# Layer 1's keys in two zero-padded copies: full-height score products in a two-layer attention kernel

## The chip, the cores and the metric

The kernel runs on all 8 cores of one Trainium2 chip; every core runs the same program on its own tokens. The metric is device time of the slowest core, in microseconds (us). TensorE multiplies matrices: a product has stationary weights (a load, LDWEIGHTS) and a moving operand (MATMUL), both with up to 128 rows, the rows being the dimension that is summed over. VectorE and ScalarE work element by element, GpSimd (POOL) issues most DMAs and does a few elementwise products, SyncE (SP) issues the other DMAs. Every engine works through its own list in order; semaphores tie the lists together.

## What is computed

Two layers of a transformer trunk run over 16 prompts of 256 tokens and 2 samples of 2048 latent tokens. Layer 0 has two full attentions. Layer 1, which the change touches, has grouped-query attention with 16 query heads, 2 key heads of 64 dimensions and a learned sink in the softmax:

```python
q, k, v = jnp.split(h @ w_in, SPLIT_O, axis=-1)      # 16 heads, 2, 2 of 64
q = apply_rope(q, cos_c, sin_c)                      # latent tokens only
k = apply_rope(k, cos_c, sin_c)
sk = sink.reshape(N_KV_C, N_HEADS_C // N_KV_C)
# prompt:  dense attention within each prompt
# latent:  keys within +-128 tokens and 512 cached context keys, one softmax
o = softmax_attend(q, k, v, HEAD_DIM ** -0.5, bias, sink=sk)
```

Each layer ends in a gated feed-forward part (up products, a width-3 convolution over tokens on the gate, SiLU, down product).

## The kernel before

Each core has two prompts (512 tokens, TP) and 514 latent queries (512 of its own and one on each side; layer 1 reads 770 key tokens around them). All activations lie with features on the 128 partitions and tokens along the free dimension.

**Heads on the partitions.** The queries are stored as 8 pairs m of heads: partitions 0 to 63 of `QcP[:, m]` and `QcS[:, m]` hold head m, which reads key head 0, and partitions 64 to 127 hold head m + 8, which reads key head 1. The keys lie the same way: key head 0 on partitions 0 to 63 and key head 1 on 64 to 127 of `KcP` (the prompt's), `KcS` (latent window, 7 tiles of 110 tokens) and `KcX` (512 cached tokens). A score tile (L807) is thus two products, `half` 0 and 1, each with 64 rows, from different partitions and to different PSUM banks.

**Attention.** `pair_attention` takes a list of units. A unit is a head pair and a chunk of queries; it has score tiles. For tile t TensorE computes the scores, then whatever `fill[0]` puts there, and then the product with the values of tile t - 2 (PV, L795). ScalarE takes the exponential of each score tile (L846). VectorE multiplies those of the window with a band mask (L886) and evacuates the unit's sums (L899, L900; with ScalarE's L826, L827 in filled units, or L902, L908 otherwise). The reciprocal is VectorE's (L872) in filled units and ScalarE's (L833, L835) in the prompt's. L865 scales the output, on GpSimd for the windowed units and on VectorE for the prompt's.

**Order of layer 1.** (1) TensorE projects the prompt's keys, queries and values (L1748, L1738); `p1_vector` sets constants and copies keys, values and odd query pairs out of PSUM. (2) The rotary part, `s1_tensor`, `s1_scalar`, `s1_vector`: two key tiles of 385 tokens, then 16 query tiles of 257. For each TensorE projects (L1806) and swaps halves (L1079), ScalarE copies (L1074), and VectorE does L1848, L1849 and L1851, the last writing `KcS` or `QcS`. (3) The prompt's attention, 8 units of 2 score tiles with four products of 256 columns each. (4) The windowed attention, 16 units of 9 score tiles: 4 of cached keys with 257 columns and 5 of the window with 110, 220, 257, 183 and 73 columns, in this or the opposite order. A unit's sums have a single pair of banks, so the first PV of a unit waits for the evacuation of the one before. Written out by hand into this attention is the prompt's other work: from tile 7 on the output product (L1916) and the norm (until tile 40), and from tile 45 (`FF0`, the start of unit 5) on the up products (L1937) with their convolution:

```python
for jj, what, part in {0: [(j + 1, 0, 0)], 1: [(j + 1, 0, 1)], 2: [(j, 1, 0), (j, 1, 1)], 4: [(j + 2, 0, 0)],
                       5: [(j + 2, 0, 1)], 7: [(j + 1, 1, 0)], 8: [(j + 1, 1, 1)]}.get(ti, ()):
```

Here `what` 0 is a gate chunk (bank 6) and 1 a value chunk (bank 7), in parts of four 512-column products. The gate bank is free again when VectorE's L1952 and L1959 have added the outer taps to what ScalarE's L1946 took from it; the value bank when L1977 has multiplied. After the windowed attention come the down product and the rest of the latent tokens' layer.

Of the kernel before, what the change touches and what calls it, by code (L numbers as in the profile page):

```python
# [7 lines left out]
F32 = mybir.dt.float32  # L8
BF16 = mybir.dt.bfloat16
# [6 lines left out]
TP = 512  # L16
# [152 lines left out]
def build_program():  # L169
# [44 lines left out]
    with st:  # L214
# [1486 lines left out]
        KcP = mem.alloc("KcP", [TP], BF16)  # L1701
        VcP = mem.alloc("VcP", [4, 192], BF16)
        kf = mem.alloc("kf1", [TP], F32)
        vf = mem.alloc("vf1", [4, 128], F32)
        QcS = mem.alloc("QcS", [8, TQ1], BF16)
        KcS = mem.alloc("KcS", [NK1T * K1T], BF16)
        VcS = mem.alloc("VcS", [NK1T, 192], BF16)
        KcX = mem.alloc("KcX", [NCTX], BF16)
# [11 lines left out]
        G.dma_start(out=KcX[:], in_=d_cck).then_inc(ld_ctx1.sem, ld_ctx1.dma())  # L1720
# [39 lines left out]
        def p1_vector():  # L1760
            V.memset(VcP[:, :, 64:128], 1.0)
            V.memset(VcX[:, :, 64:128], 1.0)
            V.tensor_copy(VcS[0:K1T, :, 64:128], cst("validk1")[0:K1T].unsqueeze(2).broadcast_to([K1T, NK1T, 64])
                          ).then_inc(c_t.sem, c_t.one())
            V.wait_ge(pk.empty, pk.done)
            V.tensor_copy(KcP[:], kf[:]).then_inc(c_k.sem, c_k.one())
            V.wait_ge(pv.empty, pv.done)
            V.tensor_copy(VcP[:].rearrange("p t (b d) -> p t b d", d=64)[:, :, 0:3:2, :],
                          vf[:].rearrange("p t (k d) -> p t k d", k=2)).then_inc(c_v.sem, c_v.one())
            for m in range(1, 8, 2):  # L1770
                V.wait_ge(pq[m].full, pq[m].at)
                V.tensor_copy(QcP[:, m, :], banks[pq[m].b]).then_inc(pq[m].empty, 1)
# [16 lines left out]
        tiles = [(1024, K1OFF + a, b - a, KcS[:, a:b]) for a, b in kcs]  # L1789
# [52 lines left out]
        def s1_vector():  # L1842
            V.wait_ge(ld_tab1.sem, 16)
            for i, (c0, o, n, out) in enumerate(tiles):
                t = turns[i]
                q, w1, w2 = temps()
                V.wait_ge(t.hp.full, t.hp.at)
                V.tensor_tensor(w2[:, 0:n], banks[t.hp.b][:, 0:n], tab1[:, 1, o:o + n], ALU.mult).then_inc(t.hp.empty, 1)  # L1848
                V.tensor_tensor(w1[:, 0:n], qgf[t.r % 2][:, 0:n], tab1[:, 0, o:o + n], ALU.mult).then_inc(own_dve.sem, own_dve.one())  # L1849
                V.wait_ge(own_dve.sem, own_dve.n)  # L1850
                V.tensor_tensor(out, w1[:, 0:n], w2[:, 0:n], ALU.add).then_inc(rp_done.sem, rp_done.one())  # L1851
                tt_last[q] = t2_last[0] = (rp_done.sem, rp_done.n)
# [9 lines left out]
        units = prompt_units(8, lambda m, half, a, b: QcP[64 * half:64 * half + 64, m, a:b],  # L1862
                             lambda m, half, a, b: KcP[64 * half:64 * half + 64, a:b],
                             lambda m, t, half: VcP[:, t, 64 * half:64 * half + 128], SC_C, lambda m: OTp[:, m, :],
                             lambda m: [(pq[m].empty, pq[m].done), (c_k.sem, 1), (c_v.sem, 1)], lambda m: (m, m + 8))
        pair_attention(units, True)
        mem.free("QcP", "KcP", "VcP")
        units = []
        for m in range(8):
            for a, b in qcs:  # L1870
                tl = [(128, [(half, KcX[64 * half:64 * half + 64, t * 128:(t + 1) * 128], QcS[64 * half:64 * half + 64, m, a:b], 0, b - a)
                             for half in range(2)], 0, b - a, None) for t in range(4)]
                vs = [(VcX, t, 128) for t in range(4)]
                for j in range(NK1T):
                    lo, hi = max(a, K1T * j - 256), min(b, K1T * j + K1T)
                    if lo < hi:
                        tl.append((K1T, [(half, KcS[64 * half:64 * half + 64, j * K1T:(j + 1) * K1T], QcS[64 * half:64 * half + 64, m, lo:hi],
                                          lo - a, hi - a) for half in range(2)], lo - a, hi - a, band[0:K1T, j, lo:hi]))
                        vs.append((VcS, j, K1T))
# [367 lines left out]
```

## Time and profile before

| | |
|---|---|
| median of 3 runs | 1433.67 us (1432.08 to 1434.69) |
| span of the profiled execution, slowest core (7) | 1431.3 us |
| spans of all cores | 1426.3 to 1431.3 us |
| time that the runs have over that span | 0.8 to 3.4 us, 2.4 at the median |
| layer 1's rotary part | 969 to 1001.5 us |
| its prompt attention | 1001.5 to 1029.5 us |
| its windowed attention | 1029.5 to about 1227 us |

The profile gives no time for the profiled execution other than this span, from its first to its last instruction, so the working is made on the span and carried over to the median. Times in the rows are counted from the span's start, on core 7. In a timeline, neighbouring instructions of one kind are one row with their count; a row's duration runs from the first start to the last end. A product's end is modelled and includes the time that its last column takes through the array, so the pace of TensorE is read from start to start. The weight loads are an engine of their own (PEld) and overlap with products.

### The profile page before, as it was taken

The numbers are of one execution on the slowest core, as the hardware profiler recorded it, in microseconds if no ns is written. First come the engines' busy times: TensorE is split into PE (matmuls) and PEld (weight loads), VectorE is DVE, ScalarE is ACT, GpSimd is POOL, SyncE is SP. The second block draws the span as 40 slices with busy tenths as digits, with TensorE's granted clock in tenths as the row PEclk, the third lists the DMA queues.
The fourth block names the chain that finished last, engine by engine and source line by source line (L and its number), as shares of the span: only waits on it lengthen the run. The fifth ranks groups of instructions, "written<-read, shape, count | busy, mean of one in ns | idle before, by whom it ended". The sixth has DMA issues, their size and how long they took to land.

```text
span 1431.3 us, 24900 instructions; the slowest of 8 cores (1426.3 to 1431.3 us)
## 1 busy us (share of the span) xinstructions
PE 1219.0 (85%) x7479; PEld 612.4 (43%) x7479; DVE 720.9 (50%) x1247; ACT 794.4 (56%) x1310; POOL 108.7 (8%) x183
## 2 busy tenths in 40 slices
PE   2745677769999888879999999989597999898995
PEld 1323344322223333335555555546242444547852
DVE  0435565555322333357656641156856888436742
ACT  2534456758999988756333321162767666334521
POOL 1040010000000000010111000000001111101100
PEclk8776888879999999989999999999787999999998
DMA  9995432214000000093888634470020555717911
GB/s 179 205 175 102 104 46 74 89 33 93 1 1 1 1 1 1 1 153 60 144 144 147 104 65 73 81 140 2 1 41 16 91 91 96 124 33 147 155 25 59
DMA packets 31756, 110.92 MB, mean 77 GB/s; under 512 B 5072, under 2 KB 8560, under 8 KB 30352
## 3 DMA queue, kind: packets, MB, share of 16 engines
q0 software_dynamic: 22736, 86.29, 36.4%
q1 hardware_dynamic: 8896, 23.02, 5.2%
q8 instruction: 72, 1.18, 0.3%
q14 instruction: 52, 0.43, 0.1%
HBM read 188.44 MB, written 5.83 MB: 136 GB/s over the span
## 4 chain that ended last, share of the span: by engine, by line
PE 72%; DVE 9%; issue 7%; DMA 6%; ACT 4%; POOL 1%; DVEq 0%; ACTq 0%; SPq 0%; POOLq 0%
PE ps L1568 18%; PE ps L795 11%; PE ps L1648 11%; PE ps L807 11%; PE ps L1937 6%; PE ps L1108 4%; DMA wkv<-w_kv 3%; PE ps L1022 3%; DMA xTs<-xc 2%; PE ps L423 2%; PE ps L1748 1%; PE ps L1916 1%; DMA wm<-w_mod 1%; DVE ot L900 1%; POOL sqw L549 1%
## 5 line engine op out<-in xcount | busy, mean ns | idle before, releaser
L846 ACT ACTIVATE pt<-ps 128x772 bf16<-128x772 f32 (+7 forms) x496 | 349.5, 741 | 99.1 <-PE ps L807 91.9
L1568 PE MATMUL ps<-h2s,wup 128*128 128x387 bf16 (+3 forms) x1408 | 199.9, 301 | 4.4 <-DMA wup<-w_up_r 2.6
L1568 PEld LDWEIGHTS ps<-h2s,wup 128*128 128x128 bf16 x1408 | 136.1, 98 | 61.8 <-issue 5.4
L1583 ACT ACTIVATE ct<-ps,consts 128x386 f32<-128x386 f32 (+2 forms) x110 | 71.3, 649 | 148.9 <-PE ps L1568 122.6
L896 DVE COPY rt<-ps 64x386 f32<-64x386 f32 (+1 forms) x24 | 14.5, 605 | 197.0 <-PE ps L795 197.0
L1608 DVE SCALAR_TENSOR_TENSOR ct<-ps,consts,ct 128x256 f32<-128x256 f32 (+3 forms) x110 | 65.0, 591 | 79.1 <-ACT ct L1583 79.0
L1648 PE MATMUL ps<-actT,wdn 128*128 128x386 bf16 (+1 forms) x528 | 99.3, 343 | 0.0
L1937 PE MATMUL ps<-h2p,wup 128*128 128x512 bf16 x352 | 92.9, 394 | 2.9 <-DVE ct L1959 2.9
L807 PE MATMUL ps<-QbT,KbT 96*128 96x386 bf16 x320 | 77.9, 324 | 14.8 <-issue 9.7
L993 DVE SCALAR_TENSOR_TENSOR xTs<-ps,mod,xTs 128x386 f32<-128x386 f32 (+2 forms) x56 | 33.4, 600 | 109.6 <-PE ps L1648 84.1
L416 ACT ACTIVATE sqr<-xTs 128x386 bf16<-128x386 f32 (+2 forms) x56 | 28.1, 509 | 108.1 <-DVE xTs L993 108.1
L1568 PE MATMUL ps<-h2p,wup 128*128 128x512 bf16 x352 | 80.7, 385 | 0.9 <-ACT rs L432 0.9
L795 PE MATMUL ps<-pt,Va 128*128 128x386 bf16 x320 | 80.2, 332 | 0.0
L795 PE MATMUL ps<-pt,Vb 128*128 128x386 bf16 x320 | 78.7, 327 | 0.5 <-ACT pt L846 0.5
L1481 POOL DMA_DIRECT2D wup<-w_up_r x66 | 35.7, 542 | 561.4 <-DVE OTs L865 269.5
L423 PE MATMUL ps<-sqr,onesb 128*128 128x512 bf16 (+3 forms) x120 | 43.3, 371 | 39.5 <-ACT sqr L416 38.3
L1611 DVE SCALAR_TENSOR_TENSOR ct<-ps,consts,ct 128x256 f32<-128x256 f32 (+3 forms) x110 | 65.1, 591 | 12.2 <-DVE ct L1608 0.9
L872 DVE RECIPROCAL rt<-rt 128x386 f32<-128x386 f32 (+1 forms) x32 | 69.2, 2161 | 2.9 <-DVE rt L906 2.8
L1648 PEld LDWEIGHTS ps<-actT,wdn 128*128 128x128 bf16 x528 | 51.2, 97 | 44.4
L416 ACT ACTIVATE sqr<-xTp 128x512 bf16<-128x512 f32 x40 | 24.2, 624 | 80.1 <-DVE xTp L993 72.5
L807 PE MATMUL ps<-QaT,KaT 64*128 64x386 bf16 x320 | 54.1, 328 | 6.1 <-ACT pt L846 1.6
L1588 ACT ACTIVATE ct<-ct 128x386 f32<-128x386 f32 (+2 forms) x110 | 54.1, 492 | 7.0 <-DVE ct L1611 6.9
(242 smaller groups left out, 1837.6 us busy)
## 6 DMA issues: line engine op xcount, KB each, us to landing
wup<-w_up_r POOLq DMA_DIRECT2D x66, 512.0 KB, 6.0
wmx<-w_mod POOLq DMA_DIRECT2D x24, 512.0 KB, 7.5
wm<-w_mod POOLq DMA_DIRECT2D x19, 512.0 KB, 7.8
wdn<-w_down_r POOLq DMA_DIRECT2D x8, 704.0 KB, 7.3
wdx<-w_down_r POOLq DMA_DIRECT2D x8, 704.0 KB, 14.2
woute<-w_out_e POOLq DMA_DIRECT2D x2, 2048.0 KB, 20.1
xTs<-xc SPq DMA_DIRECT2D x2, 1544.0 KB, 26.0
w<-w_mod POOLq DMA_DIRECT2D x5, 512.0 KB, 28.2
```

The source lines that it names most:

```text
L423: T.matmul(banks[N.h.b][:, 0:N.n], onesb[:], sqr[g % 4][:, 0:N.n], start=(c == 0), stop=(c == 7)).then_inc(n_mm.sem, n_mm.one())
L795: ins = T.matmul(banks[un["acc"][half].b][:, c0:c1], v_, pt[(un["t0"] + tt) % 6][:nk, half, c0:c1], start=first, stop=last_)
L807: ins = T.matmul(banks[h.b + half][:nk, c0:c1], k_, q_, start=True, stop=True)
L846: A.activation(pt[t % 6][:nk, :, a:b], ps[:nk, h.b:h.b + 2, a:b], AF.Exp, scale=un["scale"]).then_inc(h.empty, 1)
L872: V.reciprocal(r_[:, 0:w], r_[:, 0:w]).then_inc(hp_rl.sem, hp_rl.one())
L1108: ins = T.matmul(banks[h.b][0:rows, 0:n], w[:, kc, c0:c0 + rows], hsrc[:, kc, hoff:hoff + n], start=(kc == 0), stop=(kc == 7))
L1568: ins = T.matmul(banks[h.b][:, 0:c1 - c0], wup[q % 4][:, kc, w0:w0 + 128], U["h"][:, kc, c0:c1], start=(kc == 0), stop=(kc == 7))
L1583: A.activation(ct[i % 4][:, 0:v1 - v0], banks[hg.b][:, s_:s_ + v1 - v0], AF.Identity, bias=cb[:, jj:jj + 1], scale=cw[:, jj, 1:2]).then_in ...
L1608: V.scalar_tensor_tensor(c_[:, :, lo:n], lg, cw[:, jj, 0:1], c_[:, :, lo:n], ALU.mult, ALU.add).then_inc(own_dve.sem, own_dve.one())
L1611: V.scalar_tensor_tensor(c_[:, :, 0:hi], rg, cw[:, jj, 2:3], c_[:, :, 0:hi], ALU.mult, ALU.add).then_inc(ff_c2.sem, ff_c2.one())
L1648: ins = T.matmul(banks[h.b][:, 0:ch["n"]], w[:, jj, :], ch["act"][:, jj, ch["off"]:ch["off"] + ch["n"]], start=(jj == 0), stop=(jj == NJ - 1))
L1937: ins = T.matmul(banks[h.b], wup[q % 4][:, kc, 128 * what:128 * what + 128], h2p[:, kc, :], start=(kc == 0), stop=(kc == 7))
```

## The change

`KcP`, `KcS` and `KcX` get a second copy. Copy 0 has key head 0 on partitions 0 to 63 and zeros on the others; copy 1 has zeros on partitions 0 to 63 and key head 1 on the others. A score product then takes copy `half` with all 128 rows and the whole query pair `QcP[:, m]` or `QcS[:, m]`; the zero rows remove the other head. Six memsets write the zeros, on VectorE in `p1_vector`. The prompt keys are copied and the latent keys written in two operations of 64 partitions, and the cached keys are loaded by two DMAs. To make room, the float32 copies `kf` and `vf` of the prompt's keys and values use two buffers of the feed-forward part (`ct[0]`, `ct[1]`); ScalarE, which writes these next, therefore waits for the two stores of the new keys and values after the prompt's attention.

```diff
--- before.py
+++ after.py
@@ -1698,14 +1698,14 @@
         h1p = mem.alloc("h1p", [8, TP], BF16)
         h1s = mem.alloc("h1s", [8, TS], BF16)
         QcP = mem.alloc("QcP", [8, TP], BF16)
-        KcP = mem.alloc("KcP", [TP], BF16)
+        KcP = mem.alloc("KcP", [2, TP], BF16)
         VcP = mem.alloc("VcP", [4, 192], BF16)
-        kf = mem.alloc("kf1", [TP], F32)
-        vf = mem.alloc("vf1", [4, 128], F32)
+        kf = ct[0]
+        vf = ct[1][:].rearrange("p (t d) -> p t d", t=4)
         QcS = mem.alloc("QcS", [8, TQ1], BF16)
-        KcS = mem.alloc("KcS", [NK1T * K1T], BF16)
+        KcS = mem.alloc("KcS", [2, NK1T * K1T], BF16)
         VcS = mem.alloc("VcS", [NK1T, 192], BF16)
-        KcX = mem.alloc("KcX", [NCTX], BF16)
+        KcX = mem.alloc("KcX", [2, NCTX], BF16)
         VcX = mem.alloc("VcX", [4, 192], BF16)
         tab1 = mem.alloc("tab1", [2, TS], F32)
         qgf = [mem.alloc("qg1%d" % i, [385], F32) for i in range(2)]
@@ -1717,7 +1717,8 @@
         for e in (Y, G):
             e.wait_ge(ff0.full, ff0.at)
         Y.dma_start(out=tab1[:], in_=d_ropeA[:, :, 0:TS]).then_inc(ld_tab1.sem, ld_tab1.dma())
-        G.dma_start(out=KcX[:], in_=d_cck).then_inc(ld_ctx1.sem, ld_ctx1.dma())
+        for b in range(2):
+            G.dma_start(out=KcX[64 * b:64 * b + 64, b, :], in_=d_cck[64 * b:64 * b + 64, :]).then_inc(ld_ctx1.sem, ld_ctx1.dma())
         for b in range(2):
             G.dma_start(out=VcX[:, :, 128 * b:128 * b + 64], in_=d_ccv[:, :, 64 * b:64 * b + 64]).then_inc(ld_ctx1.sem, ld_ctx1.dma())
         G.dma_start(out=wouto[:], in_=d_wouto).then_inc(ld_wouto.sem, ld_wouto.dma())
@@ -1760,10 +1761,14 @@
         def p1_vector():
             V.memset(VcP[:, :, 64:128], 1.0)
             V.memset(VcX[:, :, 64:128], 1.0)
+            for t_ in (KcP, KcS, KcX):
+                V.memset(t_[64:128, 0, :], 0.0)
+                V.memset(t_[0:64, 1, :], 0.0)
             V.tensor_copy(VcS[0:K1T, :, 64:128], cst("validk1")[0:K1T].unsqueeze(2).broadcast_to([K1T, NK1T, 64])
                           ).then_inc(c_t.sem, c_t.one())
             V.wait_ge(pk.empty, pk.done)
-            V.tensor_copy(KcP[:], kf[:]).then_inc(c_k.sem, c_k.one())
+            V.tensor_copy(KcP[0:64, 0, :], kf[0:64, :])
+            V.tensor_copy(KcP[64:128, 1, :], kf[64:128, :]).then_inc(c_k.sem, c_k.one())
             V.wait_ge(pv.empty, pv.done)
             V.tensor_copy(VcP[:].rearrange("p t (b d) -> p t b d", d=64)[:, :, 0:3:2, :],
                           vf[:].rearrange("p t (k d) -> p t k d", k=2)).then_inc(c_v.sem, c_v.one())
@@ -1786,7 +1791,7 @@
         kcs = [(0, 385), (385, 770)]
         qcs = [(0, 257), (257, 514)]
         turns = []
-        tiles = [(1024, K1OFF + a, b - a, KcS[:, a:b]) for a, b in kcs]
+        tiles = [(1024, K1OFF + a, b - a, [KcS[64 * i:64 * i + 64, i, a:b] for i in range(2)]) for a, b in kcs]
         tiles += [(128 * m, Q1OFF + a, b - a, QcS[:, m, a:b]) for m in range(8) for a, b in qcs]
         sv, nsv = [], 0
         for i in range(len(tiles)):
@@ -1848,7 +1853,11 @@
                 V.tensor_tensor(w2[:, 0:n], banks[t.hp.b][:, 0:n], tab1[:, 1, o:o + n], ALU.mult).then_inc(t.hp.empty, 1)
                 V.tensor_tensor(w1[:, 0:n], qgf[t.r % 2][:, 0:n], tab1[:, 0, o:o + n], ALU.mult).then_inc(own_dve.sem, own_dve.one())
                 V.wait_ge(own_dve.sem, own_dve.n)
-                V.tensor_tensor(out, w1[:, 0:n], w2[:, 0:n], ALU.add).then_inc(rp_done.sem, rp_done.one())
+                if i < len(kcs):
+                    V.tensor_tensor(out[0], w1[0:64, 0:n], w2[0:64, 0:n], ALU.add)
+                    V.tensor_tensor(out[1], w1[64:128, 0:n], w2[64:128, 0:n], ALU.add).then_inc(rp_done.sem, rp_done.one())
+                else:
+                    V.tensor_tensor(out, w1[:, 0:n], w2[:, 0:n], ALU.add).then_inc(rp_done.sem, rp_done.one())
                 tt_last[q] = t2_last[0] = (rp_done.sem, rp_done.n)
 
         s1_tensor()
@@ -1859,22 +1868,23 @@
 
         OTp = mem.alloc("OTp1", [8, TP], BF16)
         OTs = mem.alloc("OTs1", [8, TQ1], BF16)
-        units = prompt_units(8, lambda m, half, a, b: QcP[64 * half:64 * half + 64, m, a:b],
-                             lambda m, half, a, b: KcP[64 * half:64 * half + 64, a:b],
+        units = prompt_units(8, lambda m, half, a, b: QcP[:, m, a:b],
+                             lambda m, half, a, b: KcP[:, half, a:b],
                              lambda m, t, half: VcP[:, t, 64 * half:64 * half + 128], SC_C, lambda m: OTp[:, m, :],
                              lambda m: [(pq[m].empty, pq[m].done), (c_k.sem, 1), (c_v.sem, 1)], lambda m: (m, m + 8))
         pair_attention(units, True)
+        A.wait_ge(st_new.sem, st_new.n)
         mem.free("QcP", "KcP", "VcP")
         units = []
         for m in range(8):
             for a, b in qcs:
-                tl = [(128, [(half, KcX[64 * half:64 * half + 64, t * 128:(t + 1) * 128], QcS[64 * half:64 * half + 64, m, a:b], 0, b - a)
+                tl = [(128, [(half, KcX[:, half, t * 128:(t + 1) * 128], QcS[:, m, a:b], 0, b - a)
                              for half in range(2)], 0, b - a, None) for t in range(4)]
                 vs = [(VcX, t, 128) for t in range(4)]
                 for j in range(NK1T):
                     lo, hi = max(a, K1T * j - 256), min(b, K1T * j + K1T)
                     if lo < hi:
-                        tl.append((K1T, [(half, KcS[64 * half:64 * half + 64, j * K1T:(j + 1) * K1T], QcS[64 * half:64 * half + 64, m, lo:hi],
+                        tl.append((K1T, [(half, KcS[:, half, j * K1T:(j + 1) * K1T], QcS[:, m, lo:hi],
                                           lo - a, hi - a) for half in range(2)], lo - a, hi - a, band[0:K1T, j, lo:hi]))
                         vs.append((VcS, j, K1T))
                 pvs = [(i, half, v_[0:nk, t, 64 * half:64 * half + 128], tl[i][2], tl[i][3], i == 0, i == len(tl) - 1)
```

## Rows read from the trace of the kernel before

**Rows 1.** VectorE's timeline, rotary part: start, us, engine, line, operation, shapes, count [idle before <- releaser].

```profile
977.58 0.56 DVE L1848 TENSOR_TENSOR u<-ps,tab 128x385 f32<-128x385 f32 x1 [0.17 <-DVE KcS L1851]
```

**Rows 2.** Stretches: length, busy us (instructions) of PE, PEld, DVE, ACT, POOL, granted clock, DMA share, GB/s.

```profile
1029.50:1050.00 20.50, 12.74 (x59) 4.56 (x58) 10.20 (x18) 9.44 (x19) 1.07 (x2) 0.58 0.38 72
...
1100.00:1150.00 50.00, 49.36 (x293) 21.74 (x290) 42.01 (x69) 33.92 (x66) 9.64 (x13) 1.00 0.52 86
```

**Rows 3.** Timeline, prompt attention and windowed units 0 to 4.

```profile
1019.81 0.69 DVE L865 TENSOR_TENSOR OTp<-ot,rt 128x512 bf16<-128x512 f32 x1 [0.17 <-DVE rt L908]
...
1023.75 0.69 DVE L865 TENSOR_TENSOR OTp<-ot,rt 128x512 bf16<-128x512 f32 x1 [0.17 <-DVE rt L908]
...
1038.27 0.60 PE L795 MATMUL ps<-pt,VcX 128*128 128x257 bf16 x2
...
1039.14 0.61 PE L795 MATMUL ps<-pt,VcX 128*128 128x257 bf16 x2
...
1071.97 0.38 PE L795 MATMUL ps<-pt,VcX 128*128 128x257 bf16 x2 [0.47 <-ACT rt L827]
...
1083.58 0.59 PE L795 MATMUL ps<-pt,VcX 128*128 128x257 bf16 x2 [4.90 <-ACT rt L827]
```

**Rows 4.** Timeline of TensorE and VectorE over one up-product unit.

```profile
1133.81 0.26 PE L795 MATMUL ps<-pt,VcS 110*128 110x110 bf16 x2
...
1134.25 0.49 DVE L899 TENSOR_SCALAR rt<-ps,esink 64x257 f32<-64x257 f32 x1 [1.60 <-PE ps L795]
...
1136.24 0.75 DVE L1959 SCALAR_TENSOR_TENSOR ct<-ps,consts,ct 128x510 f32<-128x510 f32 x1
...
1137.14 1.02 PE L1937 MATMUL ps<-h2p,wup 128*128 128x512 bf16 x4
...
1141.73 0.74 DVE L1959 SCALAR_TENSOR_TENSOR ct<-ps,consts,ct 128x510 f32<-128x510 f32 x1
...
1143.15 1.04 PE L1937 MATMUL ps<-h2p,wup 128*128 128x512 bf16 x4
...
1145.78 0.49 DVE L899 TENSOR_SCALAR rt<-ps,esink 64x257 f32<-64x257 f32 x1 [1.46 <-PE ps L795]
```

**Rows 5.** Timeline of TensorE among the up products: PV (L795), score (L807), up (L1937).

```profile
1104.77 0.39 PE L795 MATMUL ps<-pt,VcX 128*128 128x257 bf16 x2
...
1105.09 0.32 PE L807 MATMUL ps<-QcS,KcS 64*110 64x257 bf16 x2
...
1105.34 0.24 PE L795 MATMUL ps<-pt,VcS 110*128 110x73 bf16 x2
...
1105.75 1.04 PE L1937 MATMUL ps<-h2p,wup 128*128 128x512 bf16 x4
...
1106.62 0.32 PE L795 MATMUL ps<-pt,VcS 110*128 110x183 bf16 x2
...
1106.87 0.26 PE L807 MATMUL ps<-QcS,KcS 64*110 64x110 bf16 x2
...
1107.06 1.04 PE L1937 MATMUL ps<-h2p,wup 128*128 128x512 bf16 x4
...
1108.26 0.28 PE L807 MATMUL ps<-QcS,KcX 64*128 64x257 bf16 x2
...
1108.47 1.04 PE L1937 MATMUL ps<-h2p,wup 128*128 128x512 bf16 x4
```

**Rows 6.** TensorE's timeline in layer 0's second attention, whose scores have 96 rows.

```profile
504.78 0.49 PE L795 MATMUL ps<-pt,Vb 128*128 128x386 bf16 x2
505.11 0.49 PE L807 MATMUL ps<-QbT,KbT 96*128 96x386 bf16 x2
505.44 0.49 PE L795 MATMUL ps<-pt,Vb 128*128 128x386 bf16 x2
```

**Rows 7.** VectorE's timeline ahead of the rotary part.

```profile
960.04 0.27 DVE L1761 MEMSET VcP<- 128x256 bf16 x1
...
975.71 0.56 DVE L1848 TENSOR_TENSOR u<-ps,tab 128x385 f32<-128x385 f32 x1 [5.76 <-PE ps L1079]
```

## The prediction

> **What bounds the kernel now.** I read the stretches by engine first, then TensorE's own timeline in layer 1's attention, then VectorE's against it, and last the part that feeds them. All that the change touches lies between 942 us and 1227 us. It holds four stretches with different limits.
>
> The rotary part, 969 to 1001.5 us: two tiles of keys and sixteen of queries go round TensorE, ScalarE and VectorE. VectorE begins the second tile 0.17 us after its own last write of the first, so its three operations a tile set the pace [rows 1].
>
> The prompt attention, 1001.5 to 1029.5: the same VectorE operation comes back after 3.94 us (1019.81, 1023.75), released by VectorE's own write [rows 3]. VectorE bounds it.
>
> The windowed attention has 16 units of 9 score tiles. Units 0 to 4 run beside the prompt's output product and its norm, units 5 to 15 beside the prompt's up products (L1937). In the latter TensorE is busy 49.4 of 50 us and VectorE 42.0 [rows 2]; one unit takes 11.53 us (1134.25 to 1145.78) [rows 4]. TensorE sets this pace. The question is how much of a shorter TensorE gets through to the period.
>
> **What a pair costs now.** At the granted clock of 1.0 (2.4 GHz) a column costs 0.42 ns: four 512-column products take 0.87 us (1105.75 to 1106.62), 0.217 each [rows 5], and 386 columns cost 0.163 [rows 6]. So two 257-column products are worth 0.219 us. But the PV pair at 1104.77 lasts until 1105.09, 0.32 us: 0.10 us pass before the 64-row pair starts. The 64-row pair then takes not the 0.107 us of one stream but 0.21 us (1108.26 to 1108.47), with 110-column weights 0.25 at 257 columns (1105.09 to 1105.34) and 0.19 at 110 (1106.87 to 1107.06) [rows 5]. Sharing the array buys nothing here: drain and exposed weight load eat it.
>
> **What a 128-row pair will cost.** The nearest rows are layer 0's second attention, whose scores use 96 rows and share nothing: PV pair, score pair, PV pair start at 504.78, 505.11, 505.44, each 0.33 us for 2 x 386 columns. That is the stream alone, with neither drain nor load in it [rows 6]. So I take 0.219 us for 257 columns, 0.188, 0.158, 0.097 and 0.066 for 220, 183, 110 and 73. Against that, 64-row pairs cost 0.10 + 0.21, and 0.10 + 0.25, 0.235, 0.22, 0.19, 0.175 (the middle ones on the line between 0.25 and 0.19). A unit has four tiles of cached keys and five of the window: it saves 4 x 0.09 + 0.13 + 0.15 + 0.16 + 0.19 + 0.21 = 1.20; with the exact starts a little less, I take 1.17 us. Bounds: 0.29 if the 0.10 us stays, 1.2 at most; a loss is possible too (rivals).
>
> The Trainium skill, page "TensorEngine Tiling (Array Packing)", Key Properties, says that changing the tiling mode drains TensorE; by that rule the 0.10 us goes, and the trace agrees with its 0.10 us. The page "TensorE: Matmul & The Clock Gate", Part 3, speaks against the change: matmuls in different row groups run concurrently. Taken alone, an estimate by it adds one stream per pair, 1871 columns or 0.78 us a unit, 12.5 us over 16 units, 1447 us in all; the row at 1108.26 shows 0.21 us, not 0.11, for such a pair.
>
> **The up-product units, 5 to 15.** If TensorE were alone, 11.53 would become 10.36. VectorE stops that twice. First, the last PV of a unit (1133.81, just ahead of the L899 that it releases at 1134.25) starts a chain on VectorE that ends with L1959 at 1136.24 + 0.75, and L1937 starts at 1137.14, 0.15 us after it, already waiting [rows 4]. The pairs in that piece, worth 0.37 us, save nothing. Second, VectorE is then occupied without pause up to the L1959 that ends at 1142.47 (1141.73 + 0.74), 8.2 us after L899, and frees the bank for the L1937 at 1143.15: this can come to 1142.61, 0.54 us earlier, not more. After it one more pair (0.09 us less) precedes the next unit's L899, now at 1145.78 after 1.46 us of idleness [rows 4]. So 11.53 becomes 11.53 - 0.54 - 0.09 = 10.90; I take 0.60 us a unit. Ten periods and half a last unit: -6.2 us. Bounds: -3.0 (0.29 a unit) and -12.1 (1.17 a unit).
>
> **Units 0 to 4.** Unit 0 runs mostly at 1.2 GHz (granted clock 0.58 on average from 1029.5 to 1050 [rows 2]): PV to PV takes 0.87 us (1038.27, 1039.14) [rows 3], and four 257-column streams at that level are 4 x 0.214 = 0.86. The cached keys gain nearly nothing, the narrower window tiles some 0.15 each: -0.8. Units 1 and 2 are TensorE's but for the wait at each unit's end (0.47 us at 1071.97, for ScalarE's evacuation [rows 3]), in which one drain of 0.10 is hidden: -1.07 each. Units 3 and 4 hold the norm, in which TensorE idles 4.90 us for ScalarE (1083.58) [rows 3]; only pairs outside it count: -0.7. Sum -3.6, between -1.5 and -4.5.
>
> **Prompt attention.** Scores of four 256-column products cost 0.44 us in place of about 0.33 and a drain. VectorE's 3.94 us cover it; without that cover it would be some 0.1 us a unit. Between this stretch and unit 0 TensorE waits for the last units' reciprocals, untouched. I take +0.1 (0 to +0.5).
>
> **What is added.** The two key tiles of the rotary part write their halves in two operations. One takes its columns' time whatever its partitions (0.56 us less 0.08 overlap), and the chain is VectorE's: 2 x 0.48 = +1.0 us on the path (bounds 0.6 and 1.1). Six memsets: 128x256 takes 0.27 us, so 512 elements at most 0.54 and 770 at most 0.81, 3.8 us together, on VectorE after 960.04. Queued behind them are the copies of KcP, VcP and QcP (one copy more, 0.4 us), which free banks for TensorE. They are hidden: VectorE idles 5.76 us before the first rotary operation at 975.71, and TensorE needs the banks in the order in which they are freed, each after eight 512-column products [rows 7]. Were the cover gone, they cost 4 us. The KcX load in two halves adds one issue on GpSimd, ahead of the output weights, which are needed only in unit 0. ScalarE's new wait is for stores issued before the rotary part; behind it stand the unit's exponentials, but the stores are over by then. Buffers that now lie in ct cost nothing.
>
> **Sum.** +1.0 + 0.1 - 3.6 - 6.2 = -8.7 us. The profiled span is 1431.3 us and becomes 1422.6. The median of the runs lies 2.4 us above it for what surrounds the span, so I predict 1433.7 - 8.7 = 1425.0 us.
>
> **Rivals.**
> - TensorE's whole saving arrives (VectorE's order is loose enough, for it idles 1.46 us a unit): -12.1 in place of -6.2, 1419.0 us. Against it: two waits on L1959 without slack. 0.12.
> - The clock. TensorE now waits on VectorE for short times among the up products, and the level falls to 1.2 GHz once more, as it does after the idle time before unit 0. A stretch of 14 us at that level does the work of some 8.5 us (0.87 against 0.53 for a tile): +5.3, 1430.3 us. Against it: 49.4 of 50 busy leaves room. 0.10.
> - The 0.10 us is not due to the row change but to changing operands, and stays: 0.29 us a unit are left, -4.1 and +1.1, 1430.7 us. The 96-row pairs speak against it [rows 6]. 0.08.
> - Slower: the load of a score's weights stays exposed behind the drain, as now, and both streams follow: 0.10 + 0.09 + 0.22 = 0.41 for 0.31, over the nine tiles +0.77 us a unit, some +11 in all with the +1.1: 1446 us. It decides from 0.09 us of exposure per tile. For it: 110-column loads are the longer ones. Against: [rows 6]. 0.07.
>
> **How the numbers follow.** The likeliest case has 0.60, what is not listed 0.03. About 2.9 us (0.2%) is what a measurement can tell from no change. Faster takes the likeliest, the first rival and half of the two that lie at 1430 to 1431: 0.80; same 0.12; slower 0.08. The range goes from under the first rival to the third, 1417.5 to 1431.0 us.
>
> **What would show it.** Right: score pairs of 257 columns 0.22 us apart and PV pairs before them 0.22 instead of 0.32; up-product units of 10.9 us with TensorE waiting for L1959 in each; first prompt scores 1 us later; prompt period 3.94. Wrong: units of 10.4 us, a pair of over 0.3 us, a new stretch at 1.2 GHz, or an idle TensorE near 965 us behind the memsets.

## The result

The changed kernel takes 1425.08 us (median of 20 runs) against 1434.93 us for the kernel before (20 runs). The ratio is 0.9937, with a 95% interval of 0.9915 to 0.9960: 9.0 us faster, between 5.7 and 12.2 (runs in which the cores of one die were slower than those of the other, at a lower clock, are left out of every ratio). The prediction was 8.7 us.

Where the time went, by stage. Each stage is read from its first instructions, and the value is the middle one of the eight cores; cores start layer 1 up to 4 us apart, so differences between stages are safer than positions.

| stage | before, us | after, us | change | predicted |
|---|---|---|---|---|
| rotary part, to the first prompt score | 25.68 | 26.45 | +0.8 | +1.0 |
| prompt attention, to the first windowed score | 28.18 | 27.69 | -0.5 | +0.1 |
| units 0 to 4, to the reciprocal of unit 4 | 73.16 | 68.71 | -4.5 | -3.6 |
| ten periods of up-product units | 115.7 | 111.4 | -4.3 | -5.9 |
| last unit, to the down product | 7.36 | 5.77 | -1.6 | -0.3 |

The changes by stage add up to -10.1 us. The slowest core of the profiled execution (6) has a span of 1422.2 us, where the prediction had 1422.6, and 9.1 less than before: from the rotary part to the end it is 10.5 us shorter, but its rotary part begins 1.4 us later (977.12 for 975.71), which is within the 4 us by which cores differ.

TensorE's timeline of the changed kernel among the up products (start, duration, engine, line, operation, names, shapes, count), to be held against [rows 5]; the line numbers of the up products moved from L1937 to L1947:

```profile
1135.05 0.39 PE L795 MATMUL ps<-pt,VcX 128*128 128x257 bf16 x2
...
1135.28 0.38 PE L807 MATMUL ps<-QcS,KcS 128*110 128x257 bf16 x2
...
1135.50 0.26 PE L795 MATMUL ps<-pt,VcS 110*128 110x110 bf16 x2
1135.60 0.32 PE L807 MATMUL ps<-QcS,KcS 128*110 128x183 bf16 x2
...
1135.80 1.02 PE L1947 MATMUL ps<-h2p,wup 128*128 128x512 bf16 x4
...
1136.98 0.26 PE L807 MATMUL ps<-QcS,KcS 128*110 128x73 bf16 x2
1137.07 1.03 PE L1947 MATMUL ps<-h2p,wup 128*128 128x512 bf16 x4
```

A PV pair of 257 columns now takes 0.23 us to the next start where it took 0.32, a score pair of 257 columns 0.22 where it took 0.25; a pair of 73 columns 0.09 where the line had 0.175. Over all pairs in undisturbed places the starts lie 0.218 us apart at 257 columns, 0.186 at 220, 0.157 at 183, 0.10 to 0.11 at 110 and 0.08 to 0.09 at 73. The streams of the two narrowest would be 0.092 and 0.061; what adds the one to three hundredths was not tried.

One up-product unit of the changed kernel, both limits of the prediction in it, against [rows 4]:

```profile
1132.02 0.75 DVE L1969 SCALAR_TENSOR_TENSOR ct<-ps,consts,ct 128x510 f32<-128x510 f32 x1
...
1132.50 0.27 PE L807 MATMUL ps<-QcS,KcS 128*110 128x110 bf16 x2
...
1132.92 1.02 PE L1947 MATMUL ps<-h2p,wup 128*128 128x512 bf16 x3 [0.15 <-DVE ct L1969]
...
1137.18 0.41 DVE L886 TENSOR_TENSOR pt<-pt,band 110x514 bf16<-110x514 bf16 x1
...
1137.51 0.74 DVE L1969 SCALAR_TENSOR_TENSOR ct<-ps,consts,ct 128x510 f32<-128x510 f32 x1
...
1137.94 0.39 PE L795 MATMUL ps<-pt,VcS 110*128 110x257 bf16 x2
...
1138.42 0.38 PE L807 MATMUL ps<-QcS,KcX 128*128 128x257 bf16 x2
...
1138.65 1.02 PE L1947 MATMUL ps<-h2p,wup 128*128 128x512 bf16 x4
...
1141.17 0.49 DVE L899 TENSOR_SCALAR rt<-ps,esink 64x257 f32<-64x257 f32 x1 [1.32 <-PE ps L795]
```

The product at 1132.92 waits for VectorE's L1969 (L1959 before), which ends at 1132.77; the score pair ahead of it needed only until about 1132.61. So the first limit is there, with some 0.3 us in each unit. The second is there too, but not alone. L1969 ends at 1138.25, and its product could come 0.15 us later, at 1138.40. It starts at 1138.65. In front of it stands the unit's first score pair, which starts 0.48 us after a PV pair that is worth 0.22. Nothing that the profile names holds it; the chain that ended last calls the time ahead of it "issue":

```profile
1138.11 0.23 PE ps L795 x2
1138.33 0.09 issue
1138.42 0.38 PE ps L807 x2
```

The view leaves out semaphore instructions; the trace has them. The four waits at a unit's start (L803, for rotary keys, values, ones and cached keys, all met long before) begin in TensorE's queue at 1137.76, 1137.86, 1137.97 and 1138.10. They stand behind the wait of the PV pair for VectorE's mask product L886, which ends at 1137.59; that wait is recorded at 1137.63. Two waits for the bank follow at 1138.21 and 1138.32, and the score's weights are loaded at 1138.39. Before the change the same four begin at 1141.97, 0.64 us ahead of the PV pair at 1142.61, while TensorE still has up products to stream.

The period is 11.12 us, not 10.90. The experiments had to show whether these waits are the 0.2 us, and where units 0 to 4 and the last unit took more than their share.

VectorE ahead of and in the rotary part, against [rows 1, 7]:

```profile
961.51 0.27 DVE L1762 MEMSET VcP<- 128x256 bf16 x1
...
962.20 0.48 DVE L1765 MEMSET KcP<- 64x512 bf16 x1
...
963.51 0.70 DVE L1765 MEMSET KcS<- 64x770 bf16 x1 [0.20 <-issue]
...
977.12 0.56 DVE L1853 TENSOR_TENSOR u<-ps,tab 128x385 f32<-128x385 f32 x1 [5.76 <-PE ps L1079]
...
978.25 0.56 DVE L1857 TENSOR_TENSOR KcS<-u,u 64x385 bf16<-64x385 f32 x1
978.82 0.56 DVE L1858 TENSOR_TENSOR KcS<-u,u 64x385 bf16<-64x385 f32 x1
979.56 0.56 DVE L1853 TENSOR_TENSOR u<-ps,tab 128x385 f32<-128x385 f32 x1 [0.17 <-DVE KcS L1858]
```

The six memsets take 4.1 us from 962.20 to 966.30, and VectorE then still idles 5.76 us ahead of the rotary part, to a hundredth what it did before: they are hidden. The second write costs 0.57 us for a tile.

### The profile page after: what moved, and what is told of

Same layout as the page of the kernel before. It is cut to its first block, busy times and chain, and to the rows that moved or that the text cites. A ratio compares the mean times of both kernels' runs of the same rounds, so it can differ in the third digit from the quotient of the medians.

```text
span 1422.2 us, 24844 instructions; the slowest of 8 cores (1417.2 to 1422.2 us)
## 1 busy us (share of the span) xinstructions
PE 1200.0 (84%) x7412; PEld 626.5 (44%) x7479; DVE 724.4 (51%) x1256; ACT 795.6 (56%) x1310; POOL 109.3 (8%) x184
## 4 chain that ended last, share of the span: by engine, by line
PE 70%; DVE 10%; issue 8%; DMA 6%; ACT 4%; POOL 1%; DVEq 0%; ACTq 0%; SPq 0%; POOLq 0%
PE ps L1568 18%; PE ps L1648 11%; PE ps L795 11%; PE ps L807 11%; PE ps L1947 5%; PE ps L1108 4%; DMA wkv<-w_kv 3%; PE ps L1022 3%; DMA xTs<-xc 2%; PE ps L423 1%; DVE ot L900 1%; DMA wm<-w_mod 1%; ACT pt L846 1%; PE ps L1386 1%; POOL sqw L549 1%
## 5 line engine op out<-in xcount | busy, mean ns | idle before, releaser
L1947 PE MATMUL ps<-h2p,wup 128*128 128x512 bf16 x337 | 86.8, 383 | 4.9 <-DVE ct L1969 3.4
L807 PE MATMUL ps<-QbT,KbT 96*128 96x386 bf16 x320 | 77.9, 324 | 11.8 <-issue 5.4
L795 PE MATMUL ps<-pt,Va 128*128 128x386 bf16 x320 | 80.2, 332 | 0.1
L795 PE MATMUL ps<-pt,Vb 128*128 128x386 bf16 x320 | 78.7, 327 | 0.4 <-ACT pt L846 0.4
L1568 PE MATMUL ps<-h2p,wup 128*128 128x512 bf16 x332 | 76.7, 385 | 2.3 <-ACT rs L432 1.1
L1611 DVE SCALAR_TENSOR_TENSOR ct<-ps,consts,ct 128x256 f32<-128x256 f32 (+3 forms) x110 | 65.0, 591 | 12.2 <-DVE ct L1608 0.9
L872 DVE RECIPROCAL rt<-rt 128x386 f32<-128x386 f32 (+1 forms) x32 | 69.1, 2160 | 2.9 <-DVE rt L906 2.8
L807 PE MATMUL ps<-QaT,KaT 64*128 64x386 bf16 x320 | 54.1, 329 | 6.3 <-ACT pt L846 1.5
## 6 DMA issues: line engine op xcount, KB each, us to landing
w<-w_mod POOLq DMA_DIRECT2D x5, 512.0 KB, 27.7
```

What stands on the lines that cost most here:

```text
L795: ins = T.matmul(banks[un["acc"][half].b][:, c0:c1], v_, pt[(un["t0"] + tt) % 6][:nk, half, c0:c1], start=first, stop=last_)
L807: ins = T.matmul(banks[h.b + half][:nk, c0:c1], k_, q_, start=True, stop=True)
L872: V.reciprocal(r_[:, 0:w], r_[:, 0:w]).then_inc(hp_rl.sem, hp_rl.one())
L1568: ins = T.matmul(banks[h.b][:, 0:c1 - c0], wup[q % 4][:, kc, w0:w0 + 128], U["h"][:, kc, c0:c1], start=(kc == 0), stop=(kc == 7))
L1611: V.scalar_tensor_tensor(c_[:, :, 0:hi], rg, cw[:, jj, 2:3], c_[:, :, 0:hi], ALU.mult, ALU.add).then_inc(ff_c2.sem, ff_c2.one())
L1947: ins = T.matmul(banks[h.b], wup[q % 4][:, kc, 128 * what:128 * what + 128], h2p[:, kc, :], start=(kc == 0), stop=(kc == 7))
```

## The experiments

All times are ratios to the kernel before on the same chip, with 95% intervals; times in us from ratios take 1434 us. Three kernels have one undisturbed run each and no ratio. A unit's length is the median distance of the reciprocals of units 4 to 14. Units 0 to 4 are the middle of the eight cores.

| kernel | ratio | unit, us | units 0 to 4 |
|---|---|---|---|
| before | 1 | 11.54 | 73.2 |
| changed | 0.9937 (0.9915 to 0.9960) | 11.12 | 68.7 |
| overhead_only | 1.0008 (0.9988 to 1.0029) | 11.54 | 73.0 |
| cached_only | 0.9971 (0.9945 to 0.9996) | 11.34 | 72.2 |
| window_only | 0.9946 (0.9930 to 0.9961) | 11.23 | 67.7 |
| prompt_only | 1.0010 (0.9996 to 1.0024) | 11.54 | 73.2 |
| prompt_64 | 0.9962 (0.9948 to 0.9976) | 11.13 | 69.1 |
| ready_once | 0.9914 (0.9893 to 0.9935) | 10.88 | 68.7 |
| ready_once_before | 1.0000 (0.9990 to 1.0010) | 11.54 | 73.2 |
| ready_once_late | 0.9895 (0.9881 to 0.9909) | 10.73 | 68.4 |
| late_before | 0.9985 (0.9974 to 0.9995) | 11.51 | 72.5 |
| no_mask_after | one run, 1421.97 us | 10.79 | 69.5 |
| no_mask_before | one run, 1431.94 us | 11.54 | 73.2 |
| same_rows | one run, 1441.19 us | 12.21 | 76.5 |

With the clock the values of units 0 to 4 move by 1 to 3 us between the cores of one run (67.6 to 69.3 in window_only, 67.5 to 70.5 in prompt_64, 66.6 to 69.8 in ready_once_late), so they rank kernels only coarsely.

**overhead_only.** Every score product of the changed kernel from 64 partitions again.

```diff
-(half, KcX[:, half, t * 128:(t + 1) * 128], QcS[:, m, a:b], 0, b - a)
+(half, KcX[64 * half:64 * half + 64, half, t * 128:(t + 1) * 128], QcS[64 * half:64 * half + 64, m, a:b], 0, b - a)
```

and likewise for KcS and KcP.

> The changed kernel with every score product taken from 64 partitions of its copy again, so the six memsets, the split writes and the two loads stay and only the full-height products are undone. Theory (the gain is TensorE's drain and exposed load): slower than before by 0.7 to 1.1 us, all of it in the rotary part, up-product units back at 11.53 us. Rival (the gain comes from the clock, which another start of the attention shifts): a good part of the 9 us stays although the products are as before.

The time is that of the kernel before, +1.1 us in the middle of an interval from -1.7 to +4.2. The rotary part has its +0.8, the units are at 11.54. The products' height makes the gain; the rest of the change costs about what was counted. One of the ten up-product periods of the kernel before takes 11.90 us and has 11.55 here, so that 0.25 of the 4.3 us of that stage are not the products' either. Its last unit took 5.87 us, though, like the changed kernel's and not the 7.36 us of the kernel before. Mean granted clock in that place, core 7 of before and core 0 of this kernel (stretch, length, busy us of PE, PEld, DVE, ACT, POOL, granted clock, DMA share, GB/s):

```profile
1207.00:1226.00 19.00, 17.38 (x99) 7.63 (x98) 14.50 (x25) 10.93 (x22) 3.89 (x5) 0.91 0.51 84
```

```profile
1207.00:1226.00 19.00, 17.11 (x102) 7.95 (x104) 15.94 (x28) 11.25 (x23) 3.98 (x5) 1.00 0.57 88
```

The kernel before has a stretch of 3.4 us at 1.2 GHz from 1220 us; this one has none, with the same products. So 1.5 of the 1.6 us that the last unit gained are the clock's and not the products'. The cores of one execution say the same: in window_only core 7 alone has such a stretch there, and from the reciprocal of unit 14 to that of unit 15 it takes 8.26 us, the other seven 6.77.

**cached_only** and **window_only.** The same edit for KcS and KcP alone, and for KcX and KcP alone.

> The changed kernel with full-height scores for the four tiles of cached keys alone; window and prompt scores take 64 rows. Theory (VectorE caps the unit, so that the pairs between a unit's last PV and the gate product of its tile 4 count nothing): two of the four tiles count, 0.19 us a unit, units of 11.3 us, 2 us faster than before in all. Rival (TensorE alone): 0.37 us a unit, units of 11.16 us, some 4.5 us faster.

> The changed kernel with full-height scores for the five window tiles alone. Theory: four of five count, up to VectorE's limit of 0.54 us: units of 11.0 to 11.15 us, 6 to 7 us faster than before; this and the cached tiles alone together save more a unit than the whole change does (0.41 us measured). Rival (TensorE alone): 0.80 us a unit, units of 10.73 us, and the parts add up to the whole.

Cached keys alone shorten a unit by 0.20 us, as the theory had it (0.19), and half of what their pairs save. Window keys alone shorten it by 0.31, less than the 0.38 to 0.53 expected. The two together would be 0.51; the whole change has 0.42. A saving that TensorE could pass on freely would be 0.37, 0.80 and 1.17. So there is a limit outside TensorE's products, and it catches the window keys more than VectorE's chain explains. The place found above tells which: a unit's first score pair starts 0.23 us behind its PV pair in cached_only and 0.37 to 0.60, mostly 0.44, in window_only and in the changed kernel. In cached_only VectorE's mask product has ended 0.8 us ahead of the PV pair, in the other two 0.35 to 0.44 ahead.

Their times, 4.2 and 7.7 us under the kernel before, hold the 1.5 us of the last unit (on seven cores of window_only), so cached_only's closeness to its rival's 4.5 us says nothing for the rival; the period decides. Window keys alone and the whole change can't be told apart by time (0.9946 and 0.9937).

**ready_once** and its control **ready_once_before.** The windowed units' start waits only ahead of the first.

```diff
-ready=[(rp_done.sem, rp_done.n), (sv[1].empty, sv[1].done), (c_t.sem, 1), (ld_ctx1.sem, ld_ctx1.n)]))
+ready=[] if units else [(rp_done.sem, rp_done.n), (sv[1].empty, sv[1].done), (c_t.sem, 1), (ld_ctx1.sem, ld_ctx1.n)]))
```

> The changed kernel with the windowed units' four start waits (rotary keys, values, ones, cached keys) only ahead of the first unit; they are long met at all others. Theory: TensorE's queue takes some 0.1 us for each wait instruction even when it is met, and at a unit's first tile that now delays the score pair and the gate product behind it by 0.2 us; without them units of 10.93 us, 2 us faster than the changed kernel. Rival (VectorE alone sets 11.12 us, the queue's waits are hidden): units stay at 11.12 us and the time is the changed kernel's within 0.3 us.

> The kernel before with the four start waits only ahead of the first windowed unit, the control for the same edit of the changed kernel. Theory (TensorE's queue runs ahead of a TensorE that is full, so met waits are hidden): units stay at 11.53 us, same time within 0.5 us. Rival (a wait instruction costs its 0.1 us wherever it stands): 0.3 to 0.4 us a unit, 4 to 6 us faster.

Both came out as the theory had it. The changed kernel's units go from 11.12 to 10.88 us (2.5 us over the ten), the kernel before stays at 11.54 and 1.0000. The times of ready_once and of the changed kernel have intervals that overlap, so the step rests on the periods. These four waits were met long ago, so nothing is waited for; they are only instructions in TensorE's queue, and begin 0.11 to 0.13 us apart. The same place in ready_once:

```profile
1136.72 0.74 DVE L1969 SCALAR_TENSOR_TENSOR ct<-ps,consts,ct 128x510 f32<-128x510 f32 x1
1137.15 0.39 PE L795 MATMUL ps<-pt,VcS 110*128 110x257 bf16 x2
1137.37 0.38 PE L807 MATMUL ps<-QcS,KcX 128*128 128x257 bf16 x2
1137.60 1.02 PE L1947 MATMUL ps<-h2p,wup 128*128 128x512 bf16 x4
```

The score pair follows its PV pair after 0.22 us, and the gate product follows the score pair after 0.23 us and L1969 (end 1137.46) after 0.14 us. So TensorE streams without a gap there, and VectorE's limit, 0.15 us behind L1969, falls on the same hundredth. The period of 10.88 agrees with the 10.90 that the prediction had reckoned from VectorE, but this place can't say which of the two sets it. What TensorE still stands idle is 0.33 us ahead of the unit's first gate product, behind the other L1969, and 0.05 to 0.07 us in three places. Before the change the four waits began early enough to cost nothing.

**no_mask_after** and **no_mask_before.** The band mask's five products a unit are left out of the computation.

```diff
-lo - a, hi - a, band[0:K1T, j, lo:hi]))
+lo - a, hi - a, None))
```

> The changed kernel without the band mask's five VectorE products a unit (the mask is left out of the computation), which frees 2.0 to 2.4 us of VectorE a unit. Theory (VectorE's occupied stretch up to the second L1959 of a unit is one of the limits, the chain from the last PV to the first L1959 the other, and the wait instructions stand beside it): units of 10.7 to 10.9 us. Rival (VectorE's load is no limit, only its chain and TensorE are): units stay at 11.12 us.

> The kernel before without the band mask (left out of the computation): the control. Theory (TensorE sets its 11.53 us): units stay at 11.45 to 11.53 us. Rival (VectorE already set the pace before): units shorten by over 0.2 us.

The changed kernel's units fall to 10.79 us; before they stay at 11.54. The same place in no_mask_after, with the four start waits still in it:

```profile
1137.39 0.39 PE L795 MATMUL ps<-pt,VcS 110*128 110x257 bf16 x2
1137.62 0.39 PE L807 MATMUL ps<-QcS,KcX 128*128 128x257 bf16 x2
```

The score pair follows after 0.23 us: the waits begin 0.83 us ahead of the PV pair, no longer held back by a wait for the mask, and cost nothing. So removing the mask and removing the waits take away the same gap, and the mask's share beyond that is 0.09 us (10.88 and 10.79). Counted from the unit's reciprocal, the second L1969 ends there 0.33 to 0.37 us earlier than in ready_once, and its gate product follows only after 0.42 us or more: the occupied stretch up to L1969 is not what sets 10.79. VectorE is a limit only once TensorE has been made shorter, and it acts at two places: its chain up to the first gate product, where TensorE still idles up to 0.33 us, and the mask product on which a PV pair waits just ahead of the four waits.

**ready_once_late** and its control **late_before.** VectorE's wait for its own evacuation is taken out of each unit's end and set ahead of the first reader.

```diff
-                    V.wait_ge(a0.empty, a0.done)
-                    if fill is None:
-                        V.wait_ge(a1.empty, a1.done)
+                    if fill is None and not recip_act:
+                        V.wait_ge(a0.empty, a0.done)
+                        V.wait_ge(a1.empty, a1.done)
```

with the same waits for the unit concerned ahead of `scale_out` and of the reciprocal.

> The changed kernel with the start waits once, and with VectorE's wait for its own evacuation moved from the end of each unit to where the result is read, out of the chain L899, L900, L1952, L1959. That chain loses the 0.18 us wait and gains 0.08 us of overlap. Theory (this chain and the occupied stretch behind it set the 10.88 us): units of 10.6 to 10.7 us, the prompt attention 1.5 to 2 us shorter for the same reason, and the time 4 us below that with the start waits once, 1418.5 us. Rival (TensorE's own work sets 10.88 us by now): units of 10.8 us or more, time 1421 us or more.

> The kernel before with the same move of VectorE's wait, the control. Theory: its units are TensorE's, and stay at 11.5 us; only the prompt attention, which is VectorE's, gains 1.5 to 2 us: 1432 us. Rival (VectorE's chain already costs in the kernel before): units under 11.4 us.

```profile
1128.96 0.49 DVE L900 TENSOR_SCALAR rt<-ps,esink 64x257 f32<-64x257 f32 x1 [1.06 <-PE ps L795]
1129.48 0.42 DVE L901 COPY ot<-ps 64x257 f32<-64x257 f32 x1
1129.93 0.75 DVE L1967 SCALAR_TENSOR_TENSOR ct<-ps,consts,ct 128x510 f32<-128x510 f32 x1
1130.80 0.75 DVE L1974 SCALAR_TENSOR_TENSOR ct<-ps,consts,ct 128x510 f32<-128x510 f32 x1
```

The tap follows the copy after 0.45 us where it took 0.60. All of these 0.15 us arrive in the period, 10.88 to 10.73, and the prompt attention's period goes from 3.94 to 3.80. The prompt attention as a stage gains 0.8 us on cores 0 to 3 (26.9) and nothing on cores 4 to 7 (27.7), where a stretch at 1.2 GHz begins 1.8 us before its end. In the kernel before the unit gains 0.03. Its 2.2 us (0.0015) do not come from the prompt attention, which takes 27.5 to 28.6 us, 28.3 in the middle, although its period is 3.80 there too; why is not shown. On five of the eight cores the last unit is 1.6 us shorter, as in overhead_only; the ten periods give 0.7 and units 0 to 4 0.6. The size was overrated: I had expected 0.2 to 0.3 a unit and 1.5 to 2 us in the prompt's stage. This is the fastest kernel of the study, 0.9895 of the kernel before, 15 us; against ready_once the intervals overlap, so that step rests on the periods.

**prompt_only** and **prompt_64.** Full-height scores in the prompt attention alone, and everywhere but there.

> The changed kernel with full-height scores in the prompt attention alone; all windowed scores take 64 rows. Theory (VectorE bounds the prompt attention; what changes there is the clock, because TensorE has more columns to stream): the stretch at 1.2 GHz that begins at 1015 to 1019 us without these products begins at 1026 to 1031 us, the prompt attention takes 27.7 us in place of 28.5, units of 11.54 us, time within 2 us of the kernel before. Rival (the products' height does not matter to the clock): stretches at 1.2 GHz as with 64 rows, prompt attention 28.5 us.

> The changed kernel with 64-row scores in the prompt attention, full-height ones in all windowed units. Theory: the clock falls to 1.2 GHz by 1020 us, the prompt attention takes 28.5 us, units of 11.11 us, and the time is 0.8 to 2 us above the changed kernel. Rival (the clock follows something else): prompt attention 27.7 us and the time of the changed kernel.

Core 6 of the changed kernel, core 0 of prompt_64 and core 0 of prompt_only, the end of the prompt attention:

```profile
1015.00:1031.20 16.20, 8.59 (x67) 5.82 (x65) 14.35 (x21) 12.67 (x17) 0.00 (x0) 1.00 0.01 2
```

```profile
1015.00:1031.20 16.20, 10.59 (x60) 5.04 (x56) 14.35 (x21) 10.96 (x15) 0.00 (x0) 0.62 0.01 2
```

```profile
1015.00:1031.20 16.20, 8.02 (x59) 4.80 (x56) 14.35 (x21) 10.81 (x15) 0.00 (x0) 0.92 0.01 2
```

VectorE is busy 14.35 us in all three. What differs is the granted clock, 1.00, 0.62 and 0.92. The prompt attention takes 27.5 to 27.9 us on the cores of the changed kernel, 28.3 to 29.0 in prompt_64 and 27.7 to 28.0 in prompt_only. TensorE's busy time of 10.59 us is the larger because its products last longer at 1.2 GHz, so it is no cause. The 10.2 us ahead of the fall at 1018.8 in prompt_64, and the same place in the changed kernel, have equal busy times:

```profile
1008.50:1018.70 10.20, 5.94 (x51) 2.96 (x49) 9.21 (x14) 8.57 (x13) 0.00 (x0) 1.00 0.01 2
```

```profile
1010.50:1020.70 10.20, 5.97 (x44) 3.93 (x44) 9.21 (x14) 8.45 (x13) 0.00 (x0) 1.00 0.01 2
```

So full-height scores kept the clock at 2.4 GHz through a stretch in which pairs let it fall to 1.2, on all eight cores of the changed kernel and on cores 0 to 3 of prompt_only; on its cores 4 to 7 the clock fell there too, for 3.4 to 6.8 us. Which property of the products it follows is not shown. The stage's -0.5, where I had +0.1, is this.

Whether it is worth anything in the end stays open. From the first rotary product to the down product cores 0 to 3 of prompt_64 take what the changed kernel's take, within 0.3 us, and its cores 4 to 7 some 2.9 us more; the times say 0.9962 against 0.9937, with intervals that overlap. overhead_only and prompt_only, which differ by the same products, have 1.0008 and 1.0010.

**same_rows.** The kernel before, both halves of a windowed score tile from partitions 0 to 63; the second head's scores are the first head's rows.

```diff
-(half, KcX[64 * half:64 * half + 64, t * 128:(t + 1) * 128], QcS[64 * half:64 * half + 64, m, a:b], 0, b - a)
+(half, KcX[0:64, t * 128:(t + 1) * 128], QcS[0:64, m, a:b], 0, b - a)
```

> The kernel before with both halves of a windowed score tile taken from partitions 0 to 63, so that the second head of a pair is computed from the first head's rows: 64-row products still, but they can't share the array. Theory (the drain belongs to the change of row height, and sharing bought one stream per pair): the 0.10 us before a pair stays and a pair of 257 columns takes 0.32 us or more in place of 0.21, so units of 12.2 us or more. Rival (sharing the array bought nothing at all, the pair was bound by its loads): the pair stays at 0.21 us and units at 11.5 us.

A single run: 1441.19 us, units of 12.21 us.

```profile
1131.10 0.39 PE L795 MATMUL ps<-pt,VcX 128*128 128x257 bf16 x2
1131.41 0.42 PE L807 MATMUL ps<-QcS,KcS 64*110 64x257 bf16 x2
1131.77 0.24 PE L795 MATMUL ps<-pt,VcS 110*128 110x73 bf16 x2
```

The 0.31 us of the PV pair stay, and the score pair takes 0.36 in place of 0.25: one more stream of 257 columns, 0.11. So the time ahead of a pair goes with the 64-row height and not with the sharing, and sharing did save a stream. It was worth 0.11 us a pair of 257 columns; the time ahead of the pair took 0.10, and behind it the pair took 0.11 to 0.14 more than its stream. That this second part is the exposed load is a reading of the sizes: the loads' own records last 0.092 us with 128-column weights and 0.122 with 110-column ones, and the excess is 0.109 and 0.142.

## Why the prediction was right, and which steps missed

**What a 128-row pair costs: right.** 0.218 us for 257 columns (0.219 said), no drain. The 96-row pairs of [rows 6] had it all. The two narrowest were up to 0.02 and 0.03 us dearer than said.

**"Sharing the array buys nothing here": half right.** The balance holds, but same_rows shows that sharing bought its stream. The rule of the Trainium skill that matmuls in different row groups run concurrently (page "TensorE: Matmul & The Clock Gate", Part 3) is thus borne out: without sharing a pair costs 0.11 us more. The rule that a change of tiling mode drains TensorE ("TensorEngine Tiling (Array Packing)", Key Properties) agrees with the 0.10 us, which stay when nothing is shared. Here the second outweighs the first, as what the pair takes beyond its stream, 0.11 us or more, comes on top.

**Up-product units: the mechanism right, its size short of one limit.** Of TensorE's 1.17 us a unit, VectorE's two chains let 0.6 through by the prediction; 0.42 came. The step that failed is "this can come to 1142.61, 0.54 us earlier": it took a freed bank for a product that can start. In the changed kernel that product starts mostly 0.38 to 0.45 us behind L1969 and not 0.15. The PV pair ahead of it now waits for VectorE's mask product until shortly before it starts, and the four met waits of the unit's start, 0.25 us a unit by ready_once, come behind that wait. With them gone, or with the mask gone, the score pair follows at once, and the unit is 10.88 or 10.79 us. Of the prediction's two VectorE limits the first is confirmed: TensorE waits up to 0.33 us for the chain in every unit, and ready_once_late takes 0.15 us off the chain and off the period. The second, the occupied stretch up to L1969, meets TensorE's own limit to a hundredth in ready_once and does not bind in no_mask_after, so that 10.88 for 10.90 is no proof of it. The rival with all of TensorE's saving (10.36 us) is ruled out.

**Units 0 to 4: -4.5 for -3.6.** Units 1 and 2 went from 10.73 and 10.76 us to 10.06 and 10.15 on the slowest cores, 0.65 each where 1.07 was said. The changed kernel's trace shows a wait there that the prediction did not have: an output product (L1916, now L1926) needs the bank that VectorE's L1933 empties.

```profile
1063.99 0.74 DVE L1933 SCALAR_TENSOR_TENSOR xTp<-ps,mod,xTp 128x512 f32<-128x512 f32 x1
...
1064.88 1.02 PE L1926 MATMUL ps<-OTp,wouto 128*128 128x512 bf16 x4 [0.21 <-DVE xTp L1933]
```

By start times TensorE stands 0.37 us there, in unit 2, and 0.12 us at a second such place, and 0.26 and 0.09 in unit 1. Before the change these places show nothing beyond the usual 0.10 to 0.14 us behind a pair. The rest came from unit 0 (-1.6 for -0.8) and from units 3 and 4 (-1.5 for -0.7), in which the stretches at 1.2 GHz shrank from 20.5, 13.7 and 3.4 us to 13.7, 6.8 and 3.4. So the mis-sized terms are two: TensorE's saving in units 1 and 2, overrated, and the clock, left at zero. No run takes L1933's wait away, so its share is read from the trace and not shown by an experiment.

**The clock rival: the wrong way round.** It had TensorE's new waits cost a stretch at 1.2 GHz. The changed kernel stayed at 2.4 GHz through all up-product units, and lost 13.7 us of such stretches in units 0 to 4, 3.4 to 6.8 in the prompt attention and 3.4 in the last unit. About 1.5 us in the last unit and 0.5 us in the prompt attention are that, and an unknown part of units 0 to 4; overhead_only has the first without any full-height product, so that it is luck of position.

**What is added: the second write 0.57 us, not 0.48; +0.8 in all for +1.0,** as later waits of the rotary loop took up the rest (VectorE's idle time in it fell from 4.9 to 4.6 us). The memsets were hidden as said, though they took 4.1 us with the gaps between them where the bound was 3.8. ScalarE's new wait adds nothing that a stage shows.

So the 8.7 us come close to the 9.0 by luck as much as by the mechanism. By stages the kernel gained 10.1 us: 1.6 less than said in the up-product units, and 0.9, 1.3, 0.6 and 0.2 more in units 0 to 4, the last unit, the prompt attention and the rotary part, of which some 2 us are the clock. That the slowest core gained only 9.1 of them comes from its later start, of which the forecast says nothing; the interval of the runs, 5.7 to 12.2 us, holds all three numbers.

## What to carry to other kernels

Read a pair of half-height products from start to start and compare it with its columns: when half-height and full-height products alternate, the time lost ahead of the pair and behind it can cost more than the shared stream saves (here 0.10 + 0.11 against 0.11 us at 257 columns), and zero-padding the weights to full height is then the cheaper form. When an engine that was full gets shorter, look for what it had hidden: the other engine's chains, and also waits in its own queue that are long met. Four such waits cost nothing while they lay under running products (before, cached_only, no_mask_after) and 0.25 us a unit where a wait for another engine held the queue just ahead of them. Forecast and check each stage by itself: a total can fit for other reasons.

## What the hardware showed that was not expected

- A met wait is not always free on TensorE: four at a unit's start, 0.11 to 0.13 us apart in the queue, are worth 0.25 us in the changed kernel and 0.00 in the kernel before (ready_once, ready_once_before). With the mask left out they stay and cost nothing (no_mask_after: score pair 0.23 us behind its PV pair, 0.44 in the changed kernel).
- With VectorE's work equal (14.35 us), full-height scores held the granted clock at 1.00 in the same window of 16.2 us in which 64-row pairs had 0.62 (changed kernel and prompt_64), although TensorE's busy time in the 10.2 us ahead of the fall was the same, 5.97 and 5.94 us.
- Two kernels with the same windowed products differ by 1.5 us in the last unit for a stretch of 3.4 us at 1.2 GHz alone (before and overhead_only), and so do two cores of one execution (window_only).
